# RWKV recurrence: group norm's first half and the inverse's first blocks beside the scores, three feature products on ScalarE, no second sum

### What does this kernel compute?

```python
kk = k * k_k
kk = kk / jnp.maximum(jnp.sqrt(jnp.sum(kk * kk, axis=-1, keepdims=True)), 1e-12)
k = k * (1.0 + (a - 1.0) * k_a)
decay = jnp.exp(-jnp.exp(w))
y = _wkv7_scan(r, decay, k, v, -kk, kk * a)   # S = S*decay + (S a) b^T + v k^T ; y = S r
y = _layer_norm(y, lnx_g, lnx_b, GN_EPS)      # per head
y = y + jnp.sum(r * k * r_k, axis=-1, keepdims=True) * v
y = y.reshape(bsz, t, c) * g
return y @ w_o
```

### Which lines change?

Sums and products are given to other engines or placed elsewhere. The product with `k_k` is made by ScalarE in eight pieces, as are `1 - k_a + k_a*a` and `r*r_k`. The decay before a token is no longer a subtraction and an exponential of its own: the scan's exponential is read one column to the left. The finish of tile t - 1 has its first four steps beside the chain of tile t, its other steps beside the inverse of tile t + 1. The first blocks `f` of both chunks and the first product of chunk 0 are emitted in `scores`; half of the inverse's final columns are copied by ScalarE. `y_tok` moves to another buffer. The core of the diff:

```diff
         def load(t):
             if t:
-                for of in (self.ew(("bk_k", t - 1)), self.ew(("rk0", t - 1)), self.ew(("dec", t - 1)), self.ew(("ar_r", t - 1)),
-                           self.ea(("e2", t - 1))):
+                for of in (self.ew(("bk_k", t - 1)), self.ew(("rk", t - 1)), self.ew(("dec", t - 1)), self.ea(("rw", t - 1))):
...
     def elementwise_pe(self, pe, t):
-        yield
         yield
         bank = self.side.take(("norms", t))
...
     def elementwise_ve(self, ve, t):
-        yield
         ve.wait_ge(*self.loaded(("r", t)))
         ve.do.tensor_tensor_scan(ec_, k.reset, w_, 0.0, ALU.mult, ALU.add).then_inc(*ew.mark(("sum", t)))
-        ve.do.tensor_tensor(pairs(kk_), pairs(k_), spread_w("a_k_k_2"), ALU.mult).then_inc(*ew.mark(("kk0", t)))
-        yield
-        ve.wait_ge(*ew(("sum", t)))
-        ve.do.tensor_tensor(w_, ec_, w_, ALU.subtract).then_inc(*ew.mark(("before", t)))
+        yield
         yield
...
+        ve.wait_ge(*ea(("k_scale", t)))
+        ve.do.tensor_tensor(k_, k_, self.k_scale, ALU.mult).then_inc(*ew.mark(("k", t)))
+        yield
-        ve.do.scalar_tensor_tensor(out=t_, in0=a_, scalar=1.0, in1=k_, op0=ALU.subtract, op1=ALU.mult).then_inc(*ew.mark(("k0", t)))
-        ve.do.tensor_tensor(pairs(t_), pairs(t_), spread_w("a_k_a_2"), ALU.mult).then_inc(*ew.mark(("k1", t)))
-        ve.do.tensor_tensor(k_, k_, t_, ALU.add).then_inc(*ew.mark(("k2", t)))
...
-        ve.do.scalar_tensor_tensor(out=ar4[:, :, 0, :], in0=chunks(kk_), scalar=-1.0, in1=chunks(w_), op0=ALU.mult,
-                                   op1=ALU.mult).then_inc(*ew.mark(("ar_a", t)))
+        ve.do.tensor_scalar(ar4[:, :, 0, 0], chunks(kk_)[:, :, 0], -1.0, None, ALU.mult).then_inc(*ew.mark(("ar_a0", t)))
+        ve.do.scalar_tensor_tensor(out=ar4[:, :, 0, 1:C], in0=chunks(kk_)[:, :, 1:C], scalar=-1.0, in1=chunks(ec_)[:, :, 0:C - 1],
+                                   op0=ALU.mult, op1=ALU.mult).then_inc(*ew.mark(("ar_a", t)))
...
-        ve.do.tensor_tensor(t_, r_, k_, ALU.mult).then_inc(*ew.mark(("rk0", t)))
-        ve.do.tensor_tensor(pairs(t_), pairs(t_), spread_w("a_r_k_2"), ALU.mult).then_inc(*ew.mark(("rk", t)))
+        ve.do.tensor_tensor(t_, self.rw_, k_, ALU.mult).then_inc(*ew.mark(("rk", t)))
...
+    def by_feature(self, ac, out, of, scale, bias=None):
+        for j in range(KT):
+            here = slice(j * P, (j + 1) * P)
+            if bias is None:
+                done = ac.do.activation(out[:, here], of[:, here], ACT.Copy, scale=self.k.col(scale, j))
+            else:
+                done = ac.do.activation(out[:, here], of[:, here], ACT.Identity, scale=self.k.col(scale, j), bias=bias[:, j:j + 1])
+        return done
+
     def elementwise_ac(self, ac, t):
-        yield
-        ac.wait_ge(*ew(("kk0", t)))
+        ac.wait_ge(*self.loaded(("r", t)))
         if t:
-            ac.wait_ge(*k.mm(("bonus", t - 1, 1)))
+            ac.wait_ge(*self.side.done(("bonus", t - 1, 1)))
+        self.by_feature(ac, self.kk_, self.k_, "a_k_k_2").then_inc(*ea.mark(("kk0", t)))
+        ac.wait_ge(*ea(("kk0", t)))
         ac.do.activation(self.t_, self.kk_, ACT.Square).then_inc(*ea.mark(("square", t)))
+        yield
+        yield
+        ac.wait_ge(*k.mm(("norms", t)))
+        ac.do.activation(self.norms, self.side.view(("norms", t))[:, 0:HEADS_A], ACT.Sqrt).then_inc(*self.side.mark(("norms", t)))
+        self.by_feature(ac, self.k_scale, self.a_, "a_k_a_2", self.rest).then_inc(*ea.mark(("k_scale", t)))
+        yield
         ac.wait_ge(*ew(("sum", t)))
         ac.do.activation(self.en_, self.ec_, ACT.Exp, scale=-1.0).then_inc(*ea.mark(("e0", t)))
...
-        ac.do.activation(self.w_, self.w_, ACT.Exp).then_inc(*ea.mark(("e1", t)))
         ac.do.activation(self.ec_, self.ec_, ACT.Exp).then_inc(*ea.mark(("e2", t)))
+        yield
+        self.by_feature(ac, self.rw_, self.r_, "a_r_k_2").then_inc(*ea.mark(("rw", t)))
...
     def scores_pe(self, pe, t):
...
+        self.turned_product(pe, t, 0)
         for h in range(2):
             bank = main.take(("v_turned", t, h))
...
     def scores_ve(self, ve, t):
...
-            for h in range(2):
-                yield
-        for h in range(2):
-            yield
+            yield
+            if c:
+                self.first_blocks(ve, t, 0)
+            yield
+        yield
+        self.first_blocks(ve, t, 1)
+        yield
...
+    def turned_product(self, pe, t, c):
+        pe.wait_ge(*self.inv_p((t, c)))
+        self.product(pe, ("p", 0, t, c), tiles(self.q_c[c], C), repeat(self.k.cst("ident2", C), KT))
+
     def inverse_pe(self, pe, t, pump):
-        for c in range(2):
-            pe.wait_ge(*self.inv_p((t, c)))
-            self.product(pe, ("p", 0, t, c), qv[c], unit_blocks)
-            pump()
+        pump()
+        self.turned_product(pe, t, 1)
+        pump()
         for i in range(1, LEVELS):
...
     def inverse_ac(self, ac, t, pump):
-        for _ in range(2 + 3 * (LEVELS - 1)):
+        for _ in range(2 + 3 * (LEVELS - 1) - 2):
+            pump()
+        for c in range(2):
+            ac.wait_ge(*self.f_ready(LEVELS - 2, t, c))
+            for s, rows in enumerate(self.both):
+                done = ac.do.copy(self.inv_columns(c, s, 0), self.columns(self.fgv(c)[0], LEVELS - 1, 0)[rows])
+            done.then_inc(*self.inv_s.mark((t, c)))
             pump()
...
     def run(self, eng, elementwise, scores, inverse, chain, finish):
...
         drain(elementwise(eng, 0), scores(eng, 0))
+        outs = [finish(eng, t) for t in range(TT)]
         for t in range(TT):
-            nxt = elementwise(eng, t + 1) if t + 1 < TT else iter(())
-            last = finish(eng, t - 1) if t else iter(())
-            inverse(eng, t, pump_of(nxt, last))
-            drain(nxt, last)
-            links, nxt = chain(eng, t), scores(eng, t + 1) if t + 1 < TT else iter(())
-            for _ in links:
+            nxt = elementwise(eng, t + 1) if t + 1 < TT else none
+            next(nxt, None)
+            out = outs[t - 2] if t >= 2 else none
+            inverse(eng, t, pump_of(nxt, out))
+            drain(nxt, out)
+            links, nxt, out = chain(eng, t), scores(eng, t + 1) if t + 1 < TT else none, outs[t - 1] if t else none
+            for i, _ in enumerate(links):
                 next(nxt, None)
                 next(nxt, None)
+                if i < 4:
+                    next(out, None)
             drain(nxt)
-        drain(finish(eng, TT - 1))
+        drain(outs[TT - 2], outs[TT - 1])
```

More of the change, by code:

```diff
@@ L1911, in __init__ @@
         self.q_c = [take(HALF) for _ in range(2)]
-        self.inv, self.rhs, self.y_tok = take(T), take(T), take(T)
+        self.inv, self.rhs, self.y_tok = take(T), take(T), k.tmp
+        self.k_scale, self.rw_ = take(T), take(T)
+        self.rest = k.small[:, 48:48 + KT]
         self.dec = [k.small[:, i * 2 * KT:(i + 1) * 2 * KT] for i in range(2)]
@@ L1924, in __init__ @@
         self.masked, self.inv_v, self.inv_p = Sig(k, "wkv_masked"), Sig(k, "wkv_inverse_v"), Sig(k, "wkv_level")
+        self.inv_s, self.rest_ready = Sig(k, "wkv_inverse_s"), Sig(k, "wkv_rest")
         self.chain_v, self.chain_s = Sig(k, "wkv_state"), Sig(k, "wkv_chain_s")
@@ L1972, in sync @@
         load_v(0)
-        for t in range(TT):
-            if t:
-                load_g(t - 1)
+        load(1)
+        load_v(1)
+        for t in range(1, TT):
             if t + 1 < TT:
                 load(t + 1)
+            load_g(t - 1)
+            if t + 1 < TT:
                 load_v(t + 1)
@@ L2007, in elementwise_pe @@
             done.then_inc(*k.mm.mark(("norms_back", t, h)))
-        for _ in range(7):
+        for _ in range(8):
             yield
@@ L2022, in elementwise_ve @@
         ar4, bk4 = (v.rearrange("p (j w s) -> p j w s", w=2, s=C) for v in (self.ar[t % 2], self.bk))
-        r_, k_, a_, w_, v_, kk_, ec_, en_, t_ = (self.r_, self.k_, self.a_, self.w_, self.v_, self.kk_, self.ec_, self.en_, self.t_)
-        yield
+        r_, k_, w_, v_, kk_, ec_, en_, t_ = self.r_, self.k_, self.w_, self.v_, self.kk_, self.ec_, self.en_, self.t_
         ve.wait_ge(*self.loaded(("r", t)))
         ve.do.tensor_tensor_scan(ec_, k.reset, w_, 0.0, ALU.mult, ALU.add).then_inc(*ew.mark(("sum", t)))
-        ve.do.tensor_tensor(pairs(kk_), pairs(k_), spread_w("a_k_k_2"), ALU.mult).then_inc(*ew.mark(("kk0", t)))
         yield
-        ve.wait_ge(*ew(("sum", t)))
-        ve.do.tensor_tensor(w_, ec_, w_, ALU.subtract).then_inc(*ew.mark(("before", t)))
         yield
@@ L2041, in elementwise_ve @@
         yield
+        ve.wait_ge(*ea(("k_scale", t)))
+        ve.do.tensor_tensor(k_, k_, self.k_scale, ALU.mult).then_inc(*ew.mark(("k", t)))
+        yield
+        ve.wait_ge(*self.side.done(("norms_back", t, 0)))
         ve.wait_ge(*self.side.done(("norms_back", t, 1)))
-        ve.do.scalar_tensor_tensor(out=t_, in0=a_, scalar=1.0, in1=k_, op0=ALU.subtract, op1=ALU.mult).then_inc(*ew.mark(("k0", t)))
```

(106 more changed lines are left out.)

1 line of the change is left out of this document (removed).

### Where does the old version spend its time?

One profiled execution on the slowest core, in us unless ns is written; L12 is line 12 of the kernel. 1 busy time (PEld: TensorE's weight loads), 2 busy tenths in 40 slices (PEclk: granted clock), 3 DMA queues, 4 the chain that ended last, 5 costly groups with the idle time before them and its releaser, 6 DMA issues.

```text
span 4203.0 us, 58800 instructions
## 1 busy us (share of the span) xinstructions
PE 3640.1 (87%) x25664; PEld 3023.3 (72%) x25664; DVE 1713.4 (41%) x2611; ACT 1436.3 (34%) x2332; POOL 1038.2 (25%) x567
## 2 busy tenths in 40 slices
PE   6994479999968888977999999899777788999997
PEld 5873467776758777866788888678566666888885
DVE  2005434564256777655211213510277653111125
ACT  4113334455423323234221212431477533122122
POOL 3210024343300000033312213332133333122222
PEclk9996579899979989988999999899788898999998
DMA  3210022344431111031111112221100221111112
GB/s 122 65 41 8 0 95 75 128 123 145 135 104 45 38 57 38 13 116 65 61 51 46 50 51 71 91 100 66 73 26 31 85 80 60 51 45 51 51 55 85
DMA packets 129297, 282.90 MB, mean 67 GB/s; under 512 B 10864, under 2 KB 60272, under 8 KB 128912
## 3 DMA queue, kind: packets, MB, share of 16 engines
q1 hardware_dynamic: 129040, 279.13, 20.1%
HBM read 232.43 MB, written 46.66 MB: 66 GB/s over the span
## 4 chain that ended last, share of the span: by engine, by line
PE 73%; DVE 16%; ACT 6%; issue 2%; DMA 1%; POOL 1%; SPq 0%; DVEq 0%; ACTq 0%
PE psum L480 56%; PE psum L2202 4%; DVE arena_float L3168 2%; PE psum L2121 1%; PE psum L2309 1%; PE psum L3043 1%; PE psum L3022 1%; DVE tmp L2709 1%; PE psum L1992 1%; ACT x_t L703 1%; PE psum L538 1%; DVE x_t L666 1%; PE psum L1106 1%; ACT arena_float32r L412 1%; DVE rena_float L523 1%
## 5 line engine op out<-in xcount | busy, mean ns | idle before, releaser
L480 PE MATMUL psum<-arena_float32r,arena_float32r 128*128 128x512 f32 x11328 | 2633.9, 394 | 108.3 <-POOL arena_float32r L419 46.1
L480 PEld LDWEIGHTS psum<-arena_float32r,arena_float32r 128*128 128x128 f32 x11328 | 2150.7, 190 | 582.8 <-POOL arena_float32r L419 50.0
L419 POOL TENSOR_TENSOR arena_float32r<-rena_float,arena_float32r 128x1024 fp32r<-128x1024 f32 x340 | 824.9, 2430 | 1673.4 <-ACT arena_float32r L412 1673.2
L412 ACT CAST arena_float32r<-rena_float 128x1024 fp32r<-128x1024 f32 x340 | 354.2, 1045 | 587.0 <-DMA rena_float<-in_w_down 298.2
L2709 DVE TENSOR_TENSOR tmp<-tmp 128x512 f32<-128x512 f32 x128 | 103.6, 841 | 507.9 <-ACT tmp L2696 507.9
L2202 PE MATMUL psum<-rena_float,rena_float 64*64 64x64 f32 x7168 | 255.7, 235 | 49.0 <-DVE rena_float L2260 23.3
L2202 PEld LDWEIGHTS psum<-rena_float,rena_float 64*64 64x64 f32 x7168 | 245.2, 149 | 63.3 <-DVE rena_float L2260 25.4
L2696 ACT ACTIVATE tmp<-psum 128x512 f32<-128x512 f32 x128 | 71.3, 597 | 466.7 <-PE psum L480 466.7
L2757 DVE TENSOR_TENSOR x_t<-x_t,psum 128x1024 f32<-128x1024 f32 (+1 forms) x64 | 61.1, 954 | 380.0 <-PE psum L480 379.9
L2284 POOL TENSOR_TENSOR rena_float<-rena_float,const 128x512 f32<-128x512 f32 x16 | 21.5, 1344 | 551.1 <-ACT rena_float L2170 551.1
L1595 DVE SCALAR_TENSOR_TENSOR rena_float<-x_t,vec,rena_float 128x511 f32<-128x511 f32 (+1 forms) x96 | 98.0, 1035 | 92.6 <-ACT rena_float L1588 92.6
(11 more groups left out here) (309 smaller groups left out, 3566.0 us busy)
## 6 DMA issues: line engine op xcount, KB each, us to landing
rena_float<-in_w_up SPq DMA_DIRECT2D x80, 512.0 KB, 3.4
rena_float<-in_w_down SPq DMA_DIRECT2D x80, 512.0 KB, 3.4
rena_float<-in_w_in SPq DMA_DIRECT2D x32, 512.0 KB, 3.5
rena_float<-in_w_kv SPq DMA_DIRECT2D x24, 512.0 KB, 3.4
x_t<-in_x_t SPq DMA_DIRECT2D x32, 256.0 KB, 6.2
rena_float<-in_w_out SPq DMA_DIRECT2D x16, 512.0 KB, 3.4
rena_float<-in_w_ple_gate SPq DMA_DIRECT2D x16, 512.0 KB, 3.4
rena_float<-in_w_r SPq DMA_DIRECT2D x16, 512.0 KB, 4.1
```

The source lines that it names most:

```text
L412: ac.do.copy(self.split(i)[0], self.whole(i)).then_inc(*self.high.mark(i))
L419: po.do.tensor_tensor(low, self.whole(i), high, ALU.subtract).then_inc(*self.low.mark(i))
L480: done = pe.do.matmul(out[:, half(h if self.h is None else n % 2)], part[:, kk, cols], x[:, kk, half(h)], start=first, stop=kk == self.kt ...
```

### What were the times without the change?

| what | value |
|---|---|
| median of three runs | 4200.03 us |
| the profiled execution | 4204.81 us, span 4203.0 us |
| PE busy | 3640.1 us (87%) |
| DVE busy | 1713.4 us (41%) |
| ACT busy | 1436.3 us (34%) |
| chain that ended last, by engine | PE 73%, DVE 16%, ACT 6% |
| 64x64 products of the inverse (L2202) | 7168 matmuls, 255.7 us busy, 49.0 us idle before |
| masks of `p` in the inverse (L2249) | 80 of 686 ns |
| preparation of k: L2043, L2045, L2048 | 8 each of 1217, 1225 and 1220 ns |
| second sum L2030, product L2027, product L2075 | 8 each of 1215, 1199 and 1220 ns |
| group norm: L2405, L2412, L2416, L2423 | 8 each of 1210, 1218, 1213 and 1176 ns |

### Faster or slower?

Slower: a run takes 0.58% more time than it did.

The changed kernel takes 4226.91 us (median of four runs, 4220.98 to 4230.33) against 4200.96 us for the kernel before: ratio 1.0058, 95% interval 1.0043 to 1.0073. It is slower by 26 us. The profiled execution took 4228.51 us, its span is 4226.7 us, 23.7 us over that of before.

A forecast was written before the change was run, and what follows sets the result against it. Each tile's path was taken as the state's chain, then an inverse where PE and DVE alternate: +5 and -4, about +1 us in each of seven tiles, tail and first preparation cancelling, giving 4206 us, range 4170 to 4238.

The forecast's parts named there:

- -4 us in each inverse: Inverse of each tile: DVE's relief shortens PE's waits around the third level, 3.5 to 4.5 us less; the start gains nothing.
- a tail and a first preparation that cancel: Ends of the recurrence: tail some 5 us longer from a left-over half finish, first tile's preparation as much shorter.
- The wait that was forecast: Chain, before the second chunk: PE waits some 4.2 us for centring 1.2, variance 1.6, root 0.2 and copy of y 1.2.
- the price of the chain: Chain of each tile: +5 us, from PE's wait of some 4.2 us and a little more for slow running after it.
- a little more at the lower rate: Chain, behind PE's wait: a small unsized addition for the lower rate that follows idle time, within the +5.
- the wait at its start: Start of the inverse: PE waits about 6 us for ACT to copy y (1.2), scale eight pieces (3.0) and square (1.0).
- The strongest way to be faster: Inverse: DVE's relief takes nearly all PE idle time, 8 us per tile, against 4 in the chain; 4175 us; faster had 0.33.

### Why was the prediction right in direction and short in size?

Forecast were 4206 us, about 6 us slower, for a sum of +5 us in each chain, -4 us in each inverse, and a tail and a first preparation that cancel. Measured were 4226.9 us, 26 us slower. The wait that was forecast is the one that costs; the size was a quarter of what was measured, and a chance of 0.40 stood for slower.

**The main cause.** The finish's first half in the chain puts ScalarE's square root ahead of its copy of y. ScalarE works in order: the root waits for VectorE's state updates, centring and sum of squares, the copy waits for the root, and PE's second chunk waits for the copy. PE idled 4.39 us there in six tiles and 4.77 us in the last, and its matmuls behind the wait ran at half the clock (3.68 us for 64 instead of 2.08). With the root alone issued behind the copy, the changed kernel took 4204.0 us: 22.9 of the 26 us were gone, the wait was 1.27 us and the 64 matmuls behind it took 2.08 us. With the finish put back into the inverse it took 4203.8 us. With the split alone in the kernel before, the wait was 4.39 us again and the time 4216.1 us. That is 15.8 of the 26 us; the other parts, which cost 3.5 us in the kernel whose finish is not split, add 10.8 to the split.

**The step that failed** is the price of the chain, "+5 in the chain": the wait was sized well (4.2 us forecast, 4.39 measured), but "a little more at the lower rate" was 2.4 us (1.6 in the first 64 matmuls, 0.8 in the next 32), and the product that moved into the chain, 1.1 us, was not in the sum. Together 7.9 us (a chain of 30.71 us instead of 22.79). Against -3.95 us in the inverse, that is about +4 in such a tile where +1 was forecast; over six tiles the trace has +19.3 us.

**The inverse** came out as forecast in its sum, 52.84 to 48.89 us, though 1.1 of that is the moved product, which the forecast had not counted; and so did the wait at its start (about 6 us forecast, 5.72 measured, with 2.44 us for the eight pieces where 3.0 had been put). It is worth seeing how little this is: VectorE lost 11.9 us of work there, PE 1.4 us of idle time. VectorE now idles 8.57 us at the start, since PE takes the norms first, which wait for ScalarE's pieces and square. With only the split made, the inverse took 46.1 us; with everything but the split, 53.5 us. Over six tiles the inverses took 298.2 us before, 261.7 with the split alone and 272.7 in the changed kernel, where putting the root behind the copy of y leaves them at 273.0: the parts added to the split lengthen what they were meant to shorten. PE's order alone is not the reason: with the norms behind the first products the kernel took 4219.6 us, about 7 us less, and the waits appeared between ScalarE's root, VectorE and PE. Which link sets the length of the inverse now was not settled.

**The strongest way to be faster**, that VectorE's relief takes nearly all of PE's idle time in the inverse, 8 us per tile (11.6 in the tile read), did not come about: 1.4 us of idle time went in the changed kernel, and 4201.6 us was the least time that any kernel with the relief reached, against 4200.3 for the kernel before.

**The ends.** The tail got 7.1 us longer (5 forecast): 5.3 are the left-over finish, 1.8 the last chunk with its slow matmuls. The first preparation, from its scan to the first product of the scores, took 25.1 us instead of 29.3, so 4.2 less (5 forecast). That the first chain started 5.9 us sooner is in part luck: with the split alone, which leaves this preparation at 29.3 us, it started 4.6 us sooner too, so the rest is not shown to be the change's. In the profiled executions 5.5 us more arise behind the recurrence, in code that the change leaves alone: the stretch of attention's score products took 286.1 us before, 291.9 changed, 288.8 to 290.0 in five variants of the changed kernel. What makes this is not shown; it may be part of the few microseconds by which those variants stay behind.

### What carries over to other kernels?

Work moved off a crowded stage must be checked on every engine for what it stands ahead of: here a 0.22 us root, waiting in order on ScalarE, held back a 1.2 us copy that another engine's next step needed. Price a new idle time of PE at more than its length, by the rows of slow matmuls that follow such waits in the same trace. Taking work from an engine that shares a stage with a chain of small dependent steps gives back only what that chain leaves: count PE's idle time in the stage and ask which wait ends each part of it.

### What did the runs show of the hardware that was not expected?

After 4.4 us without matmuls, PE, which had been busy at clock 1.00, ran the next 3.6 us at 0.50; after a wait of 1.27 us in the same place, with the root behind the copy, it ran at 1.00 and took 2.08 us for 64 matmuls. A second wait of 1.40 us, after 4.8 us of work, was followed in the tile shown by 2.1 us at 0.84 and 2.7 us at 0.50. With these two waits the chain took 27.0 to 27.8 us in some tiles and 29.2 to 29.5 in others, so the same short waits are not always paid alike. ScalarE's eight pieces of 128x128 take 2.44 us with a scale by feature, and 3.19 us where a bias by feature is added; VectorE's pass over the same 128x1024 with a vector spread over it took 1.2 us. So moving the product with `k_k` cost ScalarE 2.44 us for the 1.2 us that it spared VectorE.
